# Output projections before the expert rows, split by token tile, with tile 1 worked off behind the choice of the first rows

**Profile.** One profiled execution on the slowest core, in us unless ns is written; L12 is line 12 of the kernel. 1 busy time (PEld: TensorE's weight loads), 2 busy tenths in 40 slices (PEclk: granted clock), 3 DMA queues, 4 the chain that ended last, 5 costly groups with the idle time before them and its releaser, 6 DMA issues.

```text
span 2577.6 us, 24814 instructions
## 1 busy us (share of the span) xinstructions
PE 2312.2 (90%) x8390; PEld 1509.4 (59%) x8390; DVE 1541.0 (60%) x3765; ACT 747.3 (29%) x2152; POOL 596.3 (23%) x529
## 2 busy tenths in 40 slices
PE   9999999999999999999998778877999997777776
PEld 8678888876888888575443333322775443233222
DVE  4744642255446413457777777776476777778775
ACT  2322100123220013334333323432343333234333
POOL 0000000000000000004444453543024453543432
PEclk9999999999999999999999999899999999999999
DMA  7314586442338754229999999999669999999996
GB/s 304 131 65 196 207 327 259 175 144 105 154 125 333 298 197 159 103 82 378 418 421 421 418 416 416 407 421 421 260 245 409 421 421 421 421 417 418 406 421 273
DMA packets 92751, 775.37 MB, mean 301 GB/s; under 512 B 10320, under 2 KB 11472, under 8 KB 12496
## 3 DMA queue, kind: packets, MB, share of 16 engines
q0 software_dynamic: 73728, 536.90, 50.4%
q1 hardware_dynamic: 18896, 236.89, 24.0%
HBM read 772.70 MB, written 1.05 MB: 300 GB/s over the span
## 4 chain that ended last, share of the span: by engine, by line
DMA 25%; PE 20%; POOL 7%; DVE 4%; issue 3%; ACT 2%; POOLq 0%; ACTq 0%
DMA weight_ring<-tables,arena 18%; PE misc L1502 8%; DMA arena<-tables,arena 7%; POOL arena L1675 4%; PE tile L299 3%; POOL weight_ring L1675 3%; PE tile L1415 2%; PE tile L312 2%; DVE weight_ring L1646 1%; DVE arena L1646 1%; PE tile L1457 1%; PE misc L1850 1%; PE tile L322 1%; PE tile L1827 0%; PE tile L1828 0%
## 5 line engine op out<-in xcount | busy, mean ns | idle before, releaser
L1502 PE MATMUL misc<-arena 128*128 128x512 f32 x1160 | 561.9, 616 | 143.4 <-ACT arena L1597 143.2
L1675 POOL DMA_INDIRECT arena<-tables,arena x290 | 341.7, 1178 | 748.6 <-DVE arena L1243 397.7
L1502 PE MATMUL misc<-weight_ring,arena 128*128 128x512 f32 x888 | 424.6, 611 | 86.8 <-ACT arena L1597 86.8
L1502 PEld LDWEIGHTS misc<-arena 128*128 128x128 f32 x1160 | 213.3, 193 | 422.7 <-ACT arena L1597 235.5
L1646 DVE CUSTOM_DVE_ANT_0 arena<-arena,memT 128x1024 f32<-128x1024 f32 x290 | 353.5, 1224 | 163.1 <-DMA arena<-tables,arena 161.0
L299 PE MATMUL tile<-xT,weight_ring 128*128 128x256 f32 x1792 | 388.6, 379 | 0.0
L299 PEld LDWEIGHTS tile<-xT,weight_ring 128*128 128x128 f32 x1792 | 340.3, 190 | 47.9 <-issue 1.8
L1646 DVE CUSTOM_DVE_ANT_0 weight_ring<-weight_ring,memT 128x1024 f32<-128x1024 f32 x222 | 271.4, 1224 | 142.4 <-DMA weight_ring<-tables,arena 141.0
L1502 PEld LDWEIGHTS misc<-weight_ring,arena 128*128 128x128 f32 x888 | 164.6, 194 | 304.3 <-issue 158.1
L1583 ACT ACTIVATE arena<-arena 128x2 f32<-128x2 f32 (+1 forms) x260 | 52.9, 203 | 787.4 <-DVE arena L1646 787.1
L1675 POOL DMA_INDIRECT weight_ring<-tables,arena x222 | 248.9, 1121 | 136.0 <-DVE arena L1243 68.3
(11 more groups left out here) (296 smaller groups left out, 2564.0 us busy)
## 6 DMA issues: line engine op xcount, KB each, us to landing
weight_ring<-panels SPq DMA_DIRECT2D x107, 2048.0 KB, 8.0
arena<-tables,arena POOLq DMA_INDIRECT x290, 14.3
weight_ring<-tables,arena POOLq DMA_INDIRECT x222, 17.5
arena<-c_rows SPq DMA_DIRECT2D x2, 1024.0 KB, 22.1
arena<-panels SPq DMA_DIRECT2D x2, 1024.0 KB, 10.3
weight_ring<-panels SPq DMA_DIRECT2D x1, 1536.0 KB, 10.9
cst<-consts SPq DMA_DIRECT2D x1, 1224.0 KB, 26.2
xT<-acts SPq DMA_DIRECT2D x1, 1024.0 KB, 5.0
```

What stands on the lines that cost most here:

```text
L1502: ins = nc.tensor.matmul(M[2 * a + b][:, :], diag[:, s % NDIAG, :], slot(rows, s)[:, D + b * 512:D + (b + 1) * 512], start=first_row, stop ...
L1675: pool.indirect_dma_start(slot(rows, s), None, tables, bass.IndirectOffsetOnAxis(idx[:, n % 2, k:k + 1], 0)).then_inc(landing(rows, s), 16)
```

**Starting point.**

- time before, median of three: 2579.93 us (2575.83 to 2580.48)
- span of the profiled execution: 2577.6 us
- PE busy: 2312.2 us (90%)
- DVE busy: 1541.0 us (60%)
- ACT busy: 747.3 us (29%)
- POOL busy: 596.3 us (23%)
- HBM read: 772.70 MB, of which the rows' queue 536.90 MB
- chain that ended last: DMA 25%, PE 20%, POOL 7%, DVE 4%
- first row asked for, layer 0 and layer 1: 1162.58 us and 1905.13 us

**Reference program.**

```python
for i in range(DEPTH):                      # DEPTH = 2
    ...
    hx = x * (1.0 + sc1) + sh1
    if mixer == 0:
        ...
        y = _block_attention(q, k_all, v_all) @ mla_w_o[j]
    else:
        y = _pool_mixer(hx, *w)             # ends in (...) @ w_out
    x = _post_norm(x, y, g1, ln_g[i, 0], ln_b[i, 0])
    x = _post_norm(x, _peer(x * (1.0 + sc2) + sh2, *pw), g2, ln_g[i, 1], ln_b[i, 1])

def _peer(h, w_q, k1, k2, u_tab, v_tab):    # 8 heads, 128 x 128 keys, top 16
    q = (h @ w_q).reshape(b, l, PEER_HEADS, 2, PEER_HALF)
    ...
    v1, i1 = lax.top_k(s1, PEER_TOPK)
    v2, i2 = lax.top_k(s2, PEER_TOPK)
    ...
    top_s, pos = lax.top_k(cand_s, PEER_TOPK)
    idx = jnp.take_along_axis(cand_i, pos, axis=-1)
    ...
        u = jnp.take(u_tab, ix, axis=0)
        a = jax.nn.gelu(jnp.einsum('ted,td->te', u, hx), approximate=False)
        vv = jnp.take(v_tab, ix, axis=0)
        return jnp.einsum('te,ted->td', gx * a, vv)
```

**Modification.** The output projection of each layer of the second block is made for token tile 0 first (64 products of 128 columns), then its norm, its queries and the choice of the first rows; the eight feature tiles of token tile 1 go between these (two behind tile 0's, one behind tile 0's queries, the other five behind the first scores), and tile 1's norm follows. The 15 + 15 idle products behind the projection are gone. The two panels of each projection are no longer in the ring: they have a place of their own in the arena, where row buffers near 0 to near 4 lie later. So the first rows go to near 5, 6, 7, and the five others join when the last feature tile of token tile 1 is made. The last two heads of the attention are worked off by token tile. Semaphores of the first half of the program are given back and used again.

```diff
-B_PANELS = ([("zi", 0), ("zi", 1), ("uq", 0), ("uq", 1), ("ukv", 0), ("wo", 0), ("wo", 1)]
+B_PANELS = ([("zi", 0), ("zi", 1), ("uq", 0), ("uq", 1), ("ukv", 0)]
             + [("pk", 0), ("pq", 1), ("pq", 2), ("pq", 3)])
-C_PANELS = ([("pin", 1), ("pin", 0), ("grp", 0), ("pout", 0), ("pout", 1)]
+C_PANELS = ([("pin", 1), ("pin", 0), ("grp", 0)]
             + [("pk", 1), ("pq", 5), ("pq", 6), ("pq", 7)])
 BC_PANELS = B_PANELS + C_PANELS
+
+STAGES = ("wo", "pout")
...
+    def made(*numbers):
+        return [(STAGES[l], i) for i in numbers]
+
+    return (made(*range(10)) + stage("qa", 0, 1, per=2) + made(10) + stage("first", 0, per=1) + made(11, 12)
+            + stage("ht", 0, 1, per=4) + made(13, 14, 15) + stage("pq", 0, 1, 2, 3, per=16) + stage("ps", 0, per=8) + stage("pq", 4, 5, 6, 7, per=16) + stage("ps", 1, per=8)
...
-        queue = deque(("near", i) for i in [*range(1, HOME), 0])
-        last, uses = {}, dict(landed_before)
+        queue = deque(("near", i) for i in [*range(HELD, HOME), *range(HELD)])
+        last, uses = {("near", i): "made" for i in range(HELD)}, dict(landed_before)
...
-        def apply_tiled_dve(dve, nth, summed):
-
-
-            halves = [slice(a * P, (a + 1) * P) for a in range(TT)]
...
+        def tile_half_pe(pe, l, a):
+
+            pe.wait_ge(sem(f"half_summed{a}"), 3 * l + 3)
+            nc.tensor.matmul(tile_centre[a], ones[:, :], rstdt[a], start=True, stop=True).then_inc(sem(f"tile_centre{a}"), 1)
+
+        def tile_sums_pe(pe, l, a):
+
+            pe.wait_ge(sem(f"tail_summed{a}"), 2 * l + 2)
+            nc.tensor.matmul(tile_shift[a], ones[:, :], sdt[a], start=True, stop=False)
+            pe.wait_ge(sem(f"squares_added{a}"), 6 * l + 6)
+            nc.tensor.matmul(tile_square[a], ones[:, :], sqt[:, 0, :], start=True, stop=False)
+            pe.wait_ge(sem(f"tile_centred{a}"), KD * l + KD)
+            nc.tensor.matmul(tile_shift[a], ones[:, :], xt[a][:, KD - 1, :], start=False, stop=True
+                             ).then_inc(sem(f"tile_shift{a}"), 1)
+            pe.wait_ge(sem(f"tile_sq{a}"), KD * l + KD)
+            nc.tensor.matmul(tile_square[a], ones[:, :], sqt[:, KD - 1, :], start=False, stop=True
+                             ).then_inc(sem(f"tile_square{a}"), 1)
+
+        def tile_centre_dve(l, a, f):
+            nc.vector.scalar_tensor_tensor(out=xt[a][:, f, :], in0=tile_centre[a], scalar=-1.0 / (4 * P),
+                                           in1=x3[:, f, token_tile(a)], op0=ALU.mult, op1=ALU.add
+                                           ).then_inc(sem(f"tile_centred{a}"), 1)
...
+        def tile_residual_dve(dve, rd, l, a, f):
+
+
+            stage, n, x = STAGES[l], KD * a + f, x3[:, :, token_tile(a)]
+            ins = nc.vector.scalar_tensor_tensor(out=x[:, f, :], in0=rd.full(stage, n)[:, 0:P], scalar=mod_part(l, 2, f),
+                                                 in1=x[:, f, :], op0=ALU.mult, op1=ALU.add)
+            rd.free(ins, stage, n)
+            rd.read_wait(stage, n)
+
+            def add_square(g):
+                dve.wait_ge(sem(f"tile_sq{a}"), KD * l + g + 1)
+                if g > 1:
+                    dve.wait_ge(sem(f"squares_added{a}"), 6 * l + g - 1)
+                nc.vector.tensor_tensor(sqt[:, 0, :], sqt[:, 0, :], sqt[:, g, :], ALU.add
+                                        ).then_inc(sem(f"squares_added{a}"), 1)
+
+            if f == 1:
+                nc.vector.tensor_tensor(rstdt[a], x[:, 0, :], x[:, 1, :], ALU.add).then_inc(sem(f"half_summed{a}"), 1)
+            if f in (2, 3):
+                dve.wait_ge(sem(f"half_summed{a}"), 3 * l + f - 1)
+                nc.vector.tensor_tensor(rstdt[a], rstdt[a], x[:, f, :], ALU.add).then_inc(sem(f"half_summed{a}"), 1)
+            if f == 5:
+                dve.wait_ge(sem(f"tile_centre{a}"), l + 1)
+                for g in range(6):
+                    tile_centre_dve(l, a, g)
+                dve.wait_ge(sem(f"tile_centred{a}"), KD * l + 6)
+                nc.vector.tensor_tensor(sdt[a], xt[a][:, 4, :], xt[a][:, 5, :], ALU.add).then_inc(sem(f"tail_summed{a}"), 1)
+                for g in (1, 2, 3):
+                    add_square(g)
...
+            if f >= 6:
+                tile_centre_dve(l, a, f)
+            if f == 6:
+                dve.wait_ge(sem(f"tile_centred{a}"), KD * l + 7)
+                dve.wait_ge(sem(f"tail_summed{a}"), 2 * l + 1)
+                nc.vector.tensor_tensor(sdt[a], sdt[a], xt[a][:, 6, :], ALU.add).then_inc(sem(f"tail_summed{a}"), 1)
+                for g in (4, 5, 6):
+                    add_square(g)
+
+        def tile_apply_dve(dve, l, a):
+
+            def shift(f):
+                nc.vector.scalar_tensor_tensor(out=xt[a][:, f, :], in0=tile_shift[a], scalar=-1.0 / D, in1=xt[a][:, f, :],
+                                               op0=ALU.mult, op1=ALU.add).then_inc(sem(f"tile_shifted{a}"), 1)
+
+            dve.wait_ge(sem(f"tile_shift_sq{a}"), l + 1)
+            dve.wait_ge(sem(f"tile_square{a}"), l + 1)
+            nc.vector.scalar_tensor_tensor(out=sdt[a], in0=tile_square[a], scalar=1.0 / D, in1=rstdt[a],
+                                           op0=ALU.mult, op1=ALU.subtract).then_inc(sem(f"tile_variance{a}"), 1)
+            for f in range(4):
+                shift(f)
+            dve.wait_ge(sem(f"tile_sd{a}"), l + 1)
+            nc.vector.reciprocal(rstdt[a], sdt[a]).then_inc(sem(f"tile_rstd{a}"), 1)
+            dve.wait_ge(sem(f"tile_rstd{a}"), l + 1)
+            for f in range(KD):
+                if f >= 4:
+                    shift(f)
+                dve.wait_ge(sem(f"tile_shifted{a}"), KD * l + f + 1)
+                nc.vector.tensor_tensor(xt[a][:, f, :], xt[a][:, f, :], rstdt[a], ALU.mult
+                                        ).then_inc(sem(f"tile_scaled{a}"), 1)
...
+        def peer_pe(e, rd, rows, l, made, ready):
+
+
+            pe, q0, stage = e.pe, 16 * l, STAGES[l]
+
+            def stage_tile(a, f):
+                bank = e.bank(stage, KD * a + f)
+                for k in range(KD):
+                    c = (f % 4 * KD + k) * P
+                    ins = nc.tensor.matmul(bank[:, 0:P], stage_w[f // 4][:, c:c + P], made[:, k, token_tile(a)],
+                                           start=(k == 0), stop=(k == KD - 1))
+                e.filled(ins, stage, KD * a + f)
+
+            pe.wait_ge(sem("stage_landed0"), 16 * (l + 1))
+            e.several_tiles(stage_w[0], stage, range(4), KD, made, P, *ready)
+            pe.wait_ge(sem("stage_landed1"), 16 * (l + 1))
+            for f in (4, 5):
+                stage_tile(0, f)
+            if l == 0:
+                pe.wait_ge(sem("ox_read"), MH + 2)
+            tile_half_pe(pe, l, 0)
+            for f in (6, 7):
+                stage_tile(0, f)
+            tile_sums_pe(pe, l, 0)
+            for f in range(2):
+                stage_tile(1, f)
...
+            first_queries("qa", 2 * l, 0)
+            stage_tile(1, 2)
+            first_scores()
+            for f in (3, 4):
+                stage_tile(1, f)
+            for i in range(2):
+                for j in range(4):
+                    turned_rows(i, j)
+            stage_tile(1, 5)
+            tile_half_pe(pe, l, 1)
+            for f in (6, 7):
+                stage_tile(1, f)
+            tile_sums_pe(pe, l, 1)
+            first_queries("pq", q0, 1)
...
+            tile_squares_act(act, l, 0)
+            tile_out_act(act, l, 0)
...
+            for i in range(2):
+                turned_rows(i)
+            tile_squares_act(act, l, 1)
+            tile_out_act(act, l, 1)
...
         def peer_dve(dve, rd, l, rows, chain):
+            for f in range(KD):
+                tile_residual_dve(dve, rd, l, 0, f)
+            tile_apply_dve(dve, l, 0)
+            for f in range(3):
+                tile_residual_dve(dve, rd, l, 1, f)
             rd.read_wait("first", l)
             first_eight(chain, l)
+            for f in range(3, KD):
+                tile_residual_dve(dve, rd, l, 1, f)
+            tile_apply_dve(dve, l, 1)
...
-                if rows.place[s] == ("near", 0) and rows.after[s] is None:
-                    pool.wait_ge(sem("norm_out"), KD * (l + 2))
-                if rows.panel[s] == "pk":
+                if rows.panel[s] == "made":
+                    rd.full(STAGES[l], TT * KD - 1)
+                elif rows.panel[s] == "pk":
...
+        units = [(h, a) for h in range(MH - 2) for a in range(TT)] + [(h, a) for a in range(TT) for h in (MH - 2, MH - 1)]
+        whole = MH - 2
...
+                def stage_panels(l):
+                    for i in range(2):
+                        sp.dma_start(stage_w[i], panels[NPANELS + DEPTH + 2 * l + i]).then_inc(sem(f"stage_landed{i}"), 16)
+
                 def tail(j):
+                    if BC_PANELS[j] == ("pq", 2):
+                        sp.wait_ge(sem("q_rotated"), ROT)
+                        stage_panels(0)
+                    if BC_PANELS[j] == ("grp", 0):
```

(169 more changed lines are left out.)

96 lines of the change are left out of this document (29 added, 67 removed).

**Forecast.** The prediction took each layer as bound by the row gather at 420 GB/s. Of 14 us per layer it counted 1 to 2 us, 3 us in two layers, no loss elsewhere: 2577 us, range 2567 to 2588.

**Outcome.** The kernel now needs 0.53% more time.

The changed kernel takes 2592.94 us (median of four, 2592.52 to 2596.1) against 2580.01 us before: ratio 1.0053, 95% interval 1.0039 to 1.0067, slower by 13 us. It was forecast at 2577 us, range 2567 to 2588.

A forecast was written before the change was run, and what follows sets the result against it.

The forecast's parts named there:

- The early first row: Start of each layer's row stream: first row about 14 us sooner, of which 1 to 2 us per layer become time.
- The mechanism: Tenth row, layer 0: waits for a buffer returned after TensorE's first row product; expected no earlier, perhaps 2 us later.
- the same work as before: Ahead of the first row product: all of tile 1's projection, norm and queries still needed; tenth row perhaps 2 us later.
- the forecast's own other side: Tile 1's norm wait without idle products: TensorE's clock falls, 4 us later per layer, 2588 us; slower by over 0.2%: 0.25.
- The slack at the tenth row: Tenth request to about 1187.5: nine first rows keep the stream busy 7.4 us, all the change can turn into time there.
- bound by the gather: Layer from its first rows on: the row stream at 420 GB/s sets the time, 2.5 us per row of 1.05 MB.

The follow-up runs named there:

- its four variants: Changed kernel with: first-eight choice behind tile 1's norm, 2589.99 us; 15 and 26 idle products, 2595.45; 7 and 12, 2589.41; late choice plus 12 idle products, 2588.53.
- the first doses: Idle products on TensorE: 100 behind the first key scores of the kernel before, 2611.98 us; 15 and 26 in the changed kernel's tile 1 waits, 2595.45 us.

**Why the prediction was wrong.**

The main cause: the work of token tile 1 reaches its first row product 7.6 us later in layer 0 and 5.4 us later in layer 1 (counted from the layer's output projection). So the tenth row of each layer, the first that needs a used buffer, is asked for 7.7 and 5.3 us later, and nothing behind it makes up for that. These two add up to 13.0 us; the spans differ by 13.1 us (2590.7 and 2577.6). In between, a first block that ended 0.6 us earlier and 0.7 us more behind the tenth rows cancel.

**The early first row was right, and worth nothing in the end.** The forecast had the first row about 14 us sooner; it came 13 us sooner in both layers. By 57.5 us from the projection's start, in layer 0, the stream of transfers had moved 8.3 MB (144 GB/s), nearly all of it rows. Before, it had moved 9.0 MB (157 GB/s), of which some 5.2 MB were three weight panels that the change loads earlier. So the change was 4.5 MB ahead, 10.7 us of a stream of 420 GB/s. Then the buffers were full and the stream stood: 398 GB/s less for 12.5 us, 60 less for 30 us and 20 less for 50 us, together 7.8 MB or 18.5 us. That makes a loss of 7.8 us by this account; layer 0 took 8.3 us more. The five buffers that join late cost nothing: the fourth row, which waits for them, is asked for at 43.0 us instead of 50.7 us.

**The mechanism was named, its size was not.** The forecast said that the tenth row waits for a buffer that TensorE gives back after its first row product, and that this product needs all of tile 1's projection, norm and queries, "the same work as before", perhaps 2 us later. It was 7.0 us later by the clock of the trace (1183.16 against 1176.21) and 7.6 us later in the layer. The step that failed was to count the work and not the order and the waits in it:

- VectorE chooses the first eight rows ahead of tile 1's last five residuals. That takes it from 1146.73 to 1152.15 us, and TensorE stands for a bank that only such a residual frees. With the choice put behind tile 1's norm, the tenth row came 4.0 and 1.8 us earlier, and the kernel took 2589.99 us instead of 2592.94.
- TensorE's clock falls in the waits that this makes, where the kernel before ran idle products. Tile 1's first queries took 6.61 instead of 3.84 us. With idle products that just filled the waits (1.6 and 2.7 us of them) they took 3.84 us, the tenth row came 3.6 and 2.5 us earlier, and the kernel took 2589.41 us. This was the forecast's own other side (a fallen clock, 4 us a layer, 2588 us); it came true, together with the first point.
- The two overlap. With both taken away the kernel took 2588.53 us, the tenth row was still 3.6 and 3.3 us later than in the kernel before, and TensorE stood 4.60 us for VectorE. VectorE has more to do when each residual and norm is cut into two tiles: in this kernel, where it works in the same order as before, it is busy 34.9 us up to its first dot product, against 31.7 us, and begins it 4.3 us later (57.9 against 53.5 us). That this is the rest was not tried alone.

The gains of these three kernels in time (3 to 4 us) are hardly clear of the noise: their ratios to the kernel before have intervals of 1.0023 to 1.0051, 1.0024 to 1.0053 and 1.0021 to 1.0042, the changed kernel's 1.0039 to 1.0067. What they show rests on the times in the traces.

The Trainium skill, "VectorE: DVE Perf Modes", section "The TRN2 errata — SBUF-src ops pay a fixed extra latency per instruction", says that an operation costs a fixed part beside its length. The trace agrees: 0.42 us for 256 columns in the kernel before, but 0.28 or 0.29 us for each 128.

**The slack at the tenth row was not slack.** The forecast took the layer as bound by the gather from the first rows on. It let 7.4 us pass between the tenth request and the moment when the stream would need it, and took delays within it as free. Shown wrong in both directions: with the first row product alone put off in the kernel before, so that the tenth row came 17.0 us later, the layer lost 16.2 us and not 10; with only the third to eighth rows held back by about 6 us, and the first product unmoved, each layer lost about 5 us.

In its place the traces show TensorE at its limit. Behind the first row products it is busy 30.00 of 30 us in both kernels, and a row's product with the query products beside it takes 2.58 us, where the stream brings a row in 2.5 us. From the second row to the 37th every row product of layer 0 stands 8.1 or 8.2 us later than before (4.6 or 4.7 us in layer 1). The delay is there nearly whole at the second row (a layer lost 8.3 and 5.4 us), and TensorE can't make it up; the holes that the stream has in the meantime (359 and 398 GB/s) add nothing up to there. The lead of the stream is needed further on. With the third to eighth rows held, the third row's product was 1.8 us late in layer 0, the 25th's 1.9 us and the 37th's 5.2 us, for there VectorE waited longer for rows to land. That a lead lost early isn't built up again fits the 2.58 us against 2.5 us, and a hold of the requests by 9.6 us before the 33rd row, which waits for its choice; this part was not tested by itself.

**What held, and what did not:** from the tenth request on, layer 1 takes 654.8 us before and 654.7 to 655.8 us in every variant but the one with held rows (657.9), although the first row moves by 17 us among them. In layer 0 the same stretch takes 682.2 us before, 682.7 in the changed kernel, and 683.6 to 684.6 us in its four variants. So 1 to 2 us more go by behind the tenth row in these four; why is open.

**What to carry to other kernels.**

Where a stream of transfers goes through a few buffers, asking for the first ones earlier wins only if the first used buffer comes back earlier too; look for the request that first needs a returned buffer, and follow the chain of waits from there to the start. Work moved ahead of a critical choice is not free because its sum is the same: an engine that serves both parts in order makes the other part wait, and TensorE's clock may fall in that wait. A full stream doesn't mean that the stream alone sets the pace: where an engine is busy without a break beside it, that engine passes on every delay. And a lead of the stream that looks like slack at one row may already be spent on a later wait, so test it with a delay or a hold before counting on it.

**What the runs showed of the hardware.**

- Products behind a wait of 1.82 us were slower: 8 products of 128 columns took 2.84 us in layer 0, where 8 took 1.79 us before the wait. The granted clock was 0.83 in 1150 to 1160 us and 0.69 in 1160 to 1170 us, so parts of these stretches ran at the lower of the two levels, 1.2 and 2.4 GHz. With 1.6 us of idle products in the wait they took 2.07 us, and the granted clock was 1.00 in both stretches. The Trainium skill, "TensorE: Matmul & The Clock Gate", section "What's actually happening", puts the clock down to how busy the engine has been, with a half-rate state; these numbers agree.
- An idle float32 product of 128x128 by 128 columns shows as two instructions in the trace and takes 0.22 us at full clock (100 took 22.33 us). Reckoned from "30 in 3.51 us" as one each, the first doses were twice too large.
- In the kernel before, the gather ran at 418 to 424 GB/s on this one core in the four stretches from 57.5 us on. The Trainium skill, "DMA: Bandwidth & Descriptors", section "Where 436 GB/s comes from", gives 435 GB/s as the fabric's ceiling and about 358 GB/s as what HBM gives a core; this case's trace is near the first and clearly above the second.
